# Matrix memory: convolution beside units 8 to 15, and three value projections with the activations stationary

## The diff under test

The values of the memory (units 4 to 7 of `mem_kv`), of the matrix memory (units 8 to 11 of `w_in`) and of the neighbourhood attention (units 24 to 27) are now multiplied as moba's values were: the activations are stationary and 512 weight columns move, so that they come out with tokens on the partitions. The twelve units become pieces of twelve matmuls; the 24 transposes are gone, and ScalarE copies each set of values out of two banks in two copies. The weights of these units are laid out differently on the host. The eight convolutions and Silus of the queries and keys move from beside units 16 to 19 to beside units 8 to 15, one to a unit, with ScalarE splitting a unit before each Silu and VectorE before each convolution. The sigmoid of the output gate and the exponentials of the stabilisers come after them, the stabilisers' columns lie in bank 7, and the first difference of scores comes after the split of unit 20.

```diff
+        def value_piece(j, bank, base=0):
+
+            for k in (2 * j, 2 * j + 1):
+                cols = slice((k % 2) * 512, (k % 2 + 1) * 512)
+                for t in range(2):
+                    for m, (a, w) in enumerate(((in_hi, w_hi), (in_lo, w_hi), (in_hi, w_lo))):
+                        mm = pe.matmul(ps[:, bank + t, :], a[:, base + k, t * P:(t + 1) * P], w[:, j, cols],
+                                       start=(k == 0 and m == 0), stop=(k == KT - 1 and m == 2))
+            mm.then_inc(unit_done, 1)
 
...
-        project_short("mem_kv", "in4", base=8, between={1: lambda: sum_squares("ln1"), 4: lambda: sum_squares("mix")})
-
-        pe.wait_ge(taken, all_taken("mem_kv"))
-        transposes(memkv[:, 4:8, :], 4, (4, 5), "mem_v")
+        project_short("mem_kv", "in4", base=8, between={1: lambda: sum_squares("ln1")}, count=4)
+        for n in range(4, 8):
+            pe.wait_ge(lo_done, place("mem_kv", n) + 1)
+            pe.wait_ge(taken, all_taken("mem_kv", 2))
+            value_piece(n % GROUP, 0, base=8)
+            if n == 4:
+                sum_squares("mix")
         first_units("w_in", "in5")
         for k in range(KT):
             mm = pe.matmul(ps[0:64 + ML_ROWS, 6, 0:S], ml_wg[:, k, :], h_t[:, k, :], start=(k == 0), stop=(k == KT - 1))
         mm.then_inc(sem("ml_gates"), 1)
-        project("w_in", None, first_group=1, groups=3)
-        pe.wait_ge(taken, all_taken("w_in", 16))
-
-
-        pe.wait_ge(*after("mem_v_natural", 2))
+        project("w_in", None, first_group=1, groups=1)
+        for n in range(8, 12):
+            pe.wait_ge(lo_done, place("w_in", n) + 1)
+            value_piece(n % GROUP, 4)
         pe.wait_ge(*after("ml_gate_rows", 1))
         for n in range(2):
             for c in range(2):
                 a = (2 * n + c) * 40
-                mm = pe.transpose(ps[:, 4, a:a + ML_ROWS], rows[0:ML_ROWS, 4 + n, c * P:(c + 1) * P],
+                mm = pe.transpose(ps[:, 7, a:a + ML_ROWS], rows[0:ML_ROWS, 4 + n, c * P:(c + 1) * P],
                                   ident[0:ML_ROWS, 0:ML_ROWS])
         mm.then_inc(sem("ml_cols"), 1)
-        transposes(proj[:, 8:12, :], 4, (5, 6), "ml_v")
+        for n in range(12, 16):
+            pe.wait_ge(lo_done, place("w_in", n) + 1)
+            pe.wait_ge(taken, all_taken("w_in", 8))
+            unit(n % GROUP)
         stream("w_in", 16)
-        pe.wait_ge(*after("ml_v_natural", 2))
-        pe.wait_ge(*after("ml_cols_taken", 3))
-        stream("w_in", 17)
...
+        def ml_stream(n):
+
+            if 24 <= n < 28:
+                pe.wait_ge(lo_done, place("w_in", n) + 1)
+                pe.wait_ge(taken, all_taken("w_in", 22))
+                value_piece(n % GROUP, 0)
+            else:
+                stream("w_in", n)
+
         ml_scores(0)
+        stream("w_in", 17)
         stream("w_in", 18)
         stream("w_in", 19)
         for h in range(4):
             if h < 3:
                 ml_scores(h + 1)
-            stream("w_in", 20 + 3 * h)
-            stream("w_in", 21 + 3 * h)
+            ml_stream(20 + 3 * h)
+            ml_stream(21 + 3 * h)
             pe.wait_ge(*after("ml_w", 2 * (h + 1)))
+            if h == 0:
+                pe.wait_ge(*after("ml_cols_taken", 3))
             if h >= 1:
...
-        pe.wait_ge(taken, all_taken("w_in", 28))
-        transposes(proj[:, 24:28, :], 4, (4, 5), "na_v")
...
-        def natural(name, tiles, banks, dst):
-            for g in range(tiles // 2):
-                act.wait_ge(*after(f"{name}_turned", g + 1))
-                act.copy(dst[:, :, 2 * g * P:2 * (g + 1) * P].rearrange("p c (t d) -> p t c d", t=2),
-                         ps[:, banks[g % len(banks)], :].rearrange("p (t c d) -> p t c d", t=2, c=2)
-                         ).then_inc(sem(f"{name}_natural"), 1)
+        def values_out(bank, dst):
+
+            act.copy(dst[0], ps[:, bank, :]).then_inc(taken, 1)
+            act.copy(dst[1], ps[:, bank + 1, :]).then_inc(taken, 3)
...
-            act.copy(memkv[:, n, :], half(n % GROUP, 0)).then_inc(taken, 1)
+            if n < GROUP:
+                act.copy(memkv[:, n, :], half(n, 0)).then_inc(taken, 1)
             high("mem_kv", n + GROUP)
...
-        natural("mem_v", 4, (4, 5), mem_vnat)
+        values_out(0, [mem_vnat[:, t, :] for t in range(2)])
...
-        project("w_in", plain(proj), first_group=1, groups=3)
-        act.wait_ge(taken, all_taken("w_in", 16))
-        act.wait_ge(*after("ml_cols", 1))
+        project("w_in", plain(proj), first_group=1, groups=1)
+        for n in range(8, 16):
+            if n < 12:
+                act.wait_ge(unit_done, FIRST["w_in"] + n + 1)
+                high("w_in", n + GROUP)
+            else:
+                stream("w_in", n, proj[:, n, :])
+            if n == 11:
+                values_out(4, [ml_vnat[:, t, :] for t in range(2)])
+            m = n - 8
+            t = m // 2 + 4 * (m % 2)
+            act.wait_ge(*after("ml_conv", m + 1))
+            act.activation(proj[:, t, :], gsq[:, m % 4, :], ACT.Silu, bias=param("ml_conv_b", t)).then_inc(sem("ml_qk"), 1)
+        act.activation(proj[:, 12:16, :], proj[:, 12:16, :], ACT.Sigmoid).then_inc(sem("ml_o"), 1)
+        act.wait_ge(*after("ml_cols_taken", 1))
         for c in range(2):
-            act.activation(mcol[:, 1, c, :], ps[:, 4, (2 + c) * 40:(2 + c) * 40 + ML_ROWS], ACT.Exp, scale=-1.0
+            act.activation(mcol[:, 1, c, :], ps[:, 7, (2 + c) * 40:(2 + c) * 40 + ML_ROWS], ACT.Exp, scale=-1.0
                            ).then_inc(sem("ml_cols_taken"), 1)
-        natural("ml_v", 4, (5, 6), ml_vnat)
-        act.activation(proj[:, 12:16, :], proj[:, 12:16, :], ACT.Sigmoid).then_inc(sem("ml_o"), 1)
-        for n in range(4):
-            stream("w_in", 16 + n, proj[:, 16 + n, :])
-            for t in (n, 4 + n):
-                act.wait_ge(*after("ml_conv", 2 * n + 1 + t // 4))
-                act.activation(proj[:, t, :], gsq[:, (2 * n + t // 4) % 4, :], ACT.Silu, bias=param("ml_conv_b", t)
-                               ).then_inc(sem("ml_qk"), 1)
+        for n in range(16, 20):
+            stream("w_in", n, proj[:, n, :])
...
+        def ml_stream(n):
+
+            if 24 <= n < 28:
+                act.wait_ge(unit_done, FIRST["w_in"] + n + 1)
+                high("w_in", n + GROUP)
+                if n == 27:
+                    values_out(0, vnat)
+            else:
+                stream("w_in", n, proj[:, n, :])
...
-        natural("na_v", 4, (4, 5), vnat)
...
-        project("w_in", first_group=1, groups=3)
-        dve.wait_ge(taken, all_taken("w_in", 16))
+        project("w_in", first_group=1, groups=1)
+        dve.wait_ge(taken, all_taken("w_in", 8))
+        for m in range(8):
+            low("w_in", 12 + m)
+            t = m // 2 + 4 * (m % 2)
+            if m >= 4:
+                dve.wait_ge(*after("ml_qk", m - 3))
+            out, src = gsq[:, m % 4, :], proj[:, t, :]
+            link(dve.tensor_scalar(out, src, param("ml_conv", 8 + t), None, ALU.mult))
+            link(dve.scalar_tensor_tensor(out[:, 1:S], src[:, 0:S - 1], param("ml_conv", t), out[:, 1:S], ALU.mult, ALU.add))
+            dve.scalar_tensor_tensor(out[:, 0:S - 1], src[:, 1:S], param("ml_conv", 16 + t), out[:, 0:S - 1],
+                                     ALU.mult, ALU.add).then_inc(sem("ml_conv"), 1)
         dve.wait_ge(*after("ml_cols", 1))
-        dve.wait_ge(*after("ml_cols_taken", 2))
         for c in range(2):
-            link(dve.tensor_copy(mcol[:, 0, c, :], ps[:, 4, c * 40:c * 40 + ML_ROWS]))
+            link(dve.tensor_copy(mcol[:, 0, c, :], ps[:, 7, c * 40:c * 40 + ML_ROWS]))
...
-        for m in range(8):
-            if m == 6:
-                ml_diff(0)
-            n, t = m // 2, m // 2 + 4 * (m % 2)
-            if m >= 4:
-                dve.wait_ge(*after("ml_qk", m - 3))
-            out, src = gsq[:, m % 4, :], proj[:, t, :]
-            link(dve.tensor_scalar(out, src, param("ml_conv", 8 + t), None, ALU.mult))
-            link(dve.scalar_tensor_tensor(out[:, 1:S], src[:, 0:S - 1], param("ml_conv", t), out[:, 1:S], ALU.mult, ALU.add))
-            dve.scalar_tensor_tensor(out[:, 0:S - 1], src[:, 1:S], param("ml_conv", 16 + t), out[:, 0:S - 1],
-                                     ALU.mult, ALU.add).then_inc(sem("ml_conv"), 1)
-            if m % 2:
-                low("w_in", 16 + n + GROUP)
+        low("w_in", 20)
+        ml_diff(0)
+        for n in range(21, 24):
+            low("w_in", n)
...
-    a["mem_kv"] = _pairs(_by_output(t["w_mem_kv_2"][0]))
-    a["w_in"] = _pairs(_by_output(np.concatenate([w_in[:, :2048], w_in[:, 2064:4112]], 1)))
+    w = t["w_mem_kv_2"][0]
+    a["mem_kv"] = _paired(np.concatenate([_rows_of(_by_output(w[:, :512])), _by_token(w[:, 512:])]))
+    by_output = lambda *at: _rows_of(_by_output(np.concatenate([w_in[:, b:e] for b, e in at], 1)))
+    a["w_in"] = _paired(np.concatenate([by_output((0, 1024)), _by_token(w_in[:, 1024:1536]),
```

(30 more changed lines are left out.)

## The computation

```python
proj = h @ w_in
ml_q, ml_k, ml_v, ml_o, ml_gates, na_qkv, xa_q, merge_pre = jnp.split(proj, split_points, axis=-1)
qk = jax.nn.silu(dwconv3(jnp.concatenate([ml_q, ml_k], axis=-1), w_conv, b_conv))   # three taps along the tokens
q, k = jnp.split(qk, 2, axis=-1)
# matrix memory, per head (4 of 128): weights from the gates times q k^T, both directions, normalised, times v
# then an RMS norm of each head, its gain, and sigmoid(ml_o) as gate
y_na = neighbourhood_attention(na_q, na_k, na_v, rpb)          # 8 heads of 64
mem_k, mem_v = jnp.split(rms_norm(mem, mem_norm_g) @ w_mem_kv, 2, axis=-1)
y_xa = memory_cross_attention(xa_q, mem_k, mem_v)              # 4 heads of 128
```

## Where the time went without the edit

| what | value |
|---|---|
| time, median of three runs | 951.67 us |
| profiled execution, its own time and its span | 948.79 us, 947.0 us |
| TensorE busy in the span | 874.0 us (92%) |
| VectorE, ScalarE busy | 603.5 us (64%), 529.3 us (56%) |
| a unit of 24 matmuls, from start to start at full clock | 2.88 us |
| one matmul with 512 columns moving (moba's value pieces, twelve each), from start to start at full clock | 0.23 us |
| eight transposes of values, at 436.19, 492.63 and 567.98 us | 1.09, 1.09 and 1.04 us |
| TensorE's wait ahead of the first unit of w_in (440.47 us), for VectorE | 3.18 us |
| granted clock of 505 to 520 us, of 540 to 560 us | 0.74, 1.00 |
| load of one activation table on ScalarE | 1.28 us |

### One profiled run, no edit

How to read it: one execution, slowest core, us unless ns; L and a number is a source line. 1 busy time by engine, 2 the same in 40 slices (tenths; PEclk the granted TensorE clock), 3 DMA queues, 4 the chain that set the end, 5 groups by cost and what they waited for, 6 DMA issues and landing times. The chain is left out here.

```text
span 947.0 us, 18006 instructions
## 1 busy us (share of the span) xinstructions
PE 874.0 (92%) x6718; PEld 810.6 (86%) x6718; DVE 603.5 (64%) x1020; ACT 529.3 (56%) x958; POOL 63.9 (7%) x63
## 2 busy tenths in 40 slices
PE   4899987989989999998998899999998999999996
PEld 2799966989989797998997788888998999999885
DVE  3387864777865854664646775555485576777643
ACT  3344554566685645574555345555744487555535
POOL 1000000300001100300000313200001200000000
PEclk9999999999999978999997999999999999999999
DMA  9899921513542421233452234443353445554531
GB/s 373 301 382 389 391 98 45 178 45 134 183 172 90 179 91 46 92 131 134 139 188 98 69 135 146 152 145 134 135 186 112 171 144 187 189 189 179 189 122 44
DMA packets 22010, 153.95 MB, mean 163 GB/s; under 512 B 2496, under 2 KB 2752, under 8 KB 3904
## 3 DMA queue, kind: packets, MB, share of 16 engines
q1 hardware_dynamic: 21168, 150.01, 43.2%
q0 software_dynamic: 784, 3.15, 0.9%
HBM read 152.10 MB, written 1.05 MB: 162 GB/s over the span
## 5 line engine op out<-in xcount | busy, mean ns | idle before, releaser
L1558 DVE TENSOR_TENSOR w_lo<-raw,w_hi 128x1024 fp32r<-128x1024 f32 x230 | 280.4, 1230 | 144.6 <-ACT w_hi L1044 144.2
L1044 ACT CAST w_hi<-raw 128x1024 fp32r<-128x1024 f32 (+1 forms) x230 | 238.3, 1051 | 115.3 <-SPq L293 39.9
L358 PE MATMUL ps<-in_hi,w_hi 128*128 128x256 f32 x1288 | 191.4, 293 | 4.4 <-DVE w_lo L1558 4.4
L358 PE MATMUL ps<-in_lo,w_hi 128*128 128x256 f32 x1288 | 184.1, 287 | 0.0
L358 PE MATMUL ps<-in_hi,w_lo 128*128 128x256 f32 x1288 | 181.6, 284 | 0.0
L358 PEld LDWEIGHTS ps<-in_hi,w_hi 128*128 128x128 f32 x1288 | 171.2, 197 | 11.1 <-issue 7.2
L358 PEld LDWEIGHTS ps<-in_lo,w_hi 128*128 128x128 f32 x1288 | 169.7, 196 | 0.0
L358 PEld LDWEIGHTS ps<-in_hi,w_lo 128*128 128x128 f32 x1288 | 167.3, 193 | 0.0
L392 PE MATMUL ps<-in_hi,w_hi 128*128 128x256 f32 x192 | 55.1, 319 | 16.1 <-DVE w_lo L1558 7.2
L392 PEld LDWEIGHTS ps<-in_hi,w_hi 128*128 128x128 f32 x192 | 42.4, 221 | 18.4 <-DVE w_lo L1558 10.9
L392 PE MATMUL ps<-in_hi,w_lo 128*128 128x256 f32 x192 | 53.5, 310 | 0.0
(11 more groups left out here) (385 smaller groups left out, 1246.1 us busy)
## 6 DMA issues: line engine op xcount, KB each, us to landing
raw<-in_mixed SPq DMA_DIRECT2D x24, 1024.0 KB, 6.3
raw<-in_ffn_up SPq DMA_DIRECT2D x22, 1024.0 KB, 4.8
raw<-in_gdn_in SPq DMA_DIRECT2D x16, 1024.0 KB, 4.7
raw<-in_w_in SPq DMA_DIRECT2D x16, 1024.0 KB, 4.7
raw<-in_merge SPq DMA_DIRECT2D x12, 1024.0 KB, 4.8
raw<-in_ffn_down SPq DMA_DIRECT2D x11, 1024.0 KB, 4.8
raw<-in_ada_first SPq DMA_DIRECT2D x8, 1024.0 KB, 8.1
raw<-in_branch SPq DMA_DIRECT2D x6, 1024.0 KB, 4.7
```

What stands on the lines that cost most here:

```text
L358: mm = pe.matmul(half(u, 0), w[:, u, k * P:(k + 1) * P], a[:, base + k, :], start=(n == 0 and k == 0), stop=(n == 2 and k == UNIT - 1))
L1044: act.copy(w_hi[:, u, :], src).then_inc(hi_done, 1)
L1558: dve.tensor_tensor(w_lo[:, u, :], src, w_hi[:, u, :].bitcast(F32), ALU.subtract).then_inc(lo_done, 1)
```

## Timing with the edit

The edit hardly moved the run time (-0.45%).

The change takes 944.0 us (median of 20 runs, 940.97 to 949.12) against 948.48 us before (median of 20 runs, 946.49 to 951.84). The ratio is 0.9955, 95% interval 0.9941 to 0.9969: 4.3 us less (0.0045 of 948.48), with 2.9 to 5.6 us inside the interval; the two medians lie 4.5 us apart. That is faster, but by less than 0.5%. The profiled execution after took 941.62 us with a span of 939.8 us; TensorE is busy 864.6 us of it in place of 874.0 us.

A forecast was written before the change was run, and what follows sets the result against it. ScalarE and VectorE taking turns were to bound the matrix memory's start. From 951.7 us it took about 2.5 us (1.7 to the first turn, 0.8 for the values), predicting 949.2 us, between 944.5 and 953.0 us.

The forecast's parts named there:

- The rounds: Beside units 8 to 15, ScalarE and VectorE run in turns, with gaps about 4.2 us, 4.5 us where a unit is copied.
- the way from them to the first turn: After eight rounds and a table load, about 36 us after unit 8: first difference at about 44 us, first turn about 54.
- the gain up to it: Up to the matrix memory's first turn of weights: 1.7 us gained, not the 5 us of waits.
- The step that failed: In the matrix memory, heads two and three stay bound by the same chain through GpSimd's masks; no gain counted there.
- The values: Twelve value pieces of 2.75 us against 2.88 us, and transposes that go: 0.8 us counted for all.
- The rival on the slow side: A round of 5.2 us in place of 4.35 us starves units 16 to 19: 957 us; chance of slower 0.10.
- the first term of the sum: The whole kernel's time before the change, taken as 951.7 us, from which the gains were subtracted.

## Review

### Why the prediction was right in direction and too small

**Main cause.** The time falls because the matrix memory's first weighted sum is ready sooner, now that the convolutions and Silus of the queries and keys run beside units 8 to 15. Counted from the product of the gates (`ml_wg`, a mark in every trace), VectorE ends that sum after 70.54 us in place of 73.58 us, 3.04 us sooner, and TensorE's second turn of weights (the transposes of a head's weighted sum) comes 3.04 us sooner too. To the neighbourhood attention's first scores it is 3.49 us (123.05 to 119.56 us). With only the convolution moved, that stretch is 2.14 us shorter and the sum ready 1.87 us sooner; with only the value projections changed, 1.00 and 0.61 us. End to end the first of these measured a ratio of 0.9985 (0.9969 to 1.0000), the second 0.9979 (0.9959 to 0.9998), and both together 0.9955. The times alone therefore don't say which part is larger; that the convolution is, rests on one trace of each kernel. TensorE doesn't idle less for it: up to the first turn 7.49 us before and 7.74 us after. The idle time has moved, from right before the first turn to ahead of the second scores.

**The rounds were right, the way from them to the first turn by luck.** It was forecast that ScalarE and VectorE would take turns, because ScalarE waits for each convolution before it splits the next unit, with rounds of about 4.2 and 4.5 us. Measured: 4.04 and 4.31 us. The first turn of weights was forecast 54 us after unit 8, and it comes 54 us after ScalarE begins the split that unit 8's end releases (467.92 to 521.86 us); the gain up to it was forecast as 1.7 us, and from the product of the gates it is 1.74 us (73.64 to 71.90 us). But two misses cancel there. Rounds and table load were to end after 36 us and the first difference of scores to come after 44 us; they end after 33.6 us and it comes after 40.0 us, as the rounds are shorter and the load (1.28 us) lies inside a wait of ScalarE for VectorE. From there to the first turn the forecast had 10 us, and it takes 14.0 us. The 1.7 us were also meant for the moved convolution alone, and alone it brings the first turn 0.83 us forward (73.64 to 72.81 us).

**The step that failed** is the one that said that the heads behind the first would stay bound by the same chain, so that nothing more came there. From the first turn to the second it is 13.21 us in place of 14.51 us, 1.30 us that the sum did not have. Before, TensorE idled 3.36 us right ahead of the first turn, and the transposes and the first third of the unit behind it ran slowly (granted clock 0.66 of full from 525 to 530 us; the unit's first eight matmuls took 2.06 us). After, these run at the full clock (1.00 from 520 to 525 us; 1.20 us), and from the first transpose to the product with the values it is 3.30 us in place of 4.61 us (521.86 to 525.16; 527.19 to 531.80). Behind that product the chain is the same, as was forecast: 9.90 us before and 9.91 us after to the second turn. It doesn't run through GpSimd's masks, though: those of the second head end at 519.44 us, VectorE takes them up at 529.81 us, and VectorE itself works without a pause from 526.71 to 535.01 us.

The slow matmuls haven't gone: they stand ten microseconds earlier, behind the wait of 6.81 us (granted clock 0.50 from 510 to 515 us), and they cost something there too. The weighted sum is ready at 520.50 us, and TensorE, still at the unit before, turns it 1.36 us later; before, it turned it 0.06 us after its end (527.13 to 527.19 us). So the forecast took the first turn for the moment at which the sum is ready: the turn comes 1.74 us sooner, the sum 3.04 us, and the 1.30 us between them come back behind the turn. From the ready sum to the second turn it is 14.57 us before and after, 14.31 and 14.60 us with the convolution and the values alone. By an estimate the second scores and the two units up to the turn take 4.4 us longer than at full clock (12.18 us, less 2.02 us that the first scores took and two units of 2.88 us). GpSimd's masks and VectorE's sum run at the same time, so only 1.36 us of these show; no run tests this by itself. With the values changed alone the first two turns are 14.55 us apart, with the convolution moved alone 13.21 us, so it is the convolution's place that shortens that distance.

**The values** were sized at 0.8 us for all three. Alone they gave 1.00 us in the stretch from the gates' product (123.05 to 122.05 us), about 0.1 us between the second layer norm's squares and that product (42.15 to 42.04 us), and 2.0 us end to end, between 0.2 and 3.9. That they would partly turn into waits is what happened: the wait for the first Silus grew from 2.11 to 3.54 us. Here matmuls of 512 columns start 227 ns apart and those of 256 columns 120 ns apart, each with a weight load of its own, so a value piece takes 2.72 to 2.75 us and saves only 0.13 to 0.16 us of a unit's 2.88 us. The Trainium skill, "TensorE: Matmul & The Clock Gate", section "Back-to-back issue gap", gives about 131 ns for 512 columns in a stream of weight loads and matmuls, and about 216 ns for a matmul by itself; the 227 ns of this trace lie near the larger figure.

**The rival on the slow side**, rounds of 5.2 us that starve units 16 to 19, did not come: one of these units waits, for 0.93 us. The clock did fall, but behind the wait for the first difference of scores.

**The level.** The larger part of the miss in the time is the first term of the sum, the 951.7 us of the kernel before: a median of three runs, of which two lay above 951 us. Over twenty runs, six of them above 951 us, it is 948.48 us. So 3.2 of the 5.2 us between 949.2 and 944.0 us come from that base, which was bad luck, and 2.0 us from the gain: 2.5 us were forecast, and the medians lie 4.5 us apart. Less the same 2.5 us, the base of twenty runs gives 946.0 us. Within the stretch the forecast of 1.7 and 0.8 us stands against 1.74 us up to the first turn, 1.30 us up to the second and 0.45 us behind it. The ratio lies where the highest chance was put, within 0.5%.

**What the change left behind.** With each Silu issued one unit later on ScalarE, and nothing else changed, the kernel takes 936.69 us (ratio to before 0.9872, 0.9846 to 0.9899). So the turns of the two engines, with the wait and the slow matmuls that come of them, cost 7.3 us of what the change could have gained (944.0 less 936.69, from different sets of runs, the second of four).

### What to carry to other kernels

When work of two engines is laid into a loop of a third, look at the order within each engine: if A waits for B's product of the same round before it hands B the next input, a round is the sum of both, not the longer one; issuing A's consumer one round later took a wait of 6.81 us away here. When a wait moves, the slow matmuls behind it move along: here they took 1.3 us behind the first turn, and ahead of it they made TensorE 1.36 us late for a sum that was ready. So measure a gain from the moment at which the last product of the other engines is ready, and not only between marks of the engine whose clock changes.

### What the runs showed that was not expected

Up to the gates' product, ahead of which only the memory's values change, the five profiles take 449.96 to 453.55 us. A part of that difference is one stretch of moba's attention. The first two products with values there, in the timelines of TensorE before and after:

```profile
123.73 1.54 PE L493 MATMUL ps<-work,memkv 128*128 128x256 f32 x4 [0.66 <-ACT work L1151]
...
130.64 0.89 PE L493 MATMUL ps<-work,memkv 128*128 128x256 f32 x4 [0.62 <-issue]
```

```profile
121.42 0.89 PE L490 MATMUL ps<-work,memkv 128*128 128x256 f32 x4 [0.66 <-ACT work L1151]
...
126.67 0.89 PE L490 MATMUL ps<-work,memkv 128*128 128x256 f32 x4 [0.61 <-issue]
```

They start 6.91 us apart before and 5.25 us after, with the same wait of 0.66 us ahead of the first; with the values alone it is 6.67 us, with the convolution alone 6.87 us, with the Silu later 5.24 us. In the profile before and in those of the two single parts the granted clock is 0.83 over 120 to 130 us, in the other two 1.00. So the same short waits (1.9 and 0.66 us, close behind each other, in all five) are followed by the lower clock in some executions and not in others, which is worth 1.4 to 1.7 us, about a third of what the whole change gains.

A table load costs ScalarE 1.28 us, and the activation behind it starts 0.01 us later (501.55 plus 1.28 is 502.83; it starts at 502.84). The Trainium skill, "ScalarE: Activation LUTs", section "What ACT_TABLE_LOAD costs", has the same 1283 ns and adds about 1380 ns of drain to every switch; the load agrees with the trace, the drain does not show in it. By an estimate from that page's drain, the two loads ahead of the split of unit 20 would have made the wait of 6.81 us about 2.8 us longer (twice 1.38 us).
